# Weight splits of an input projection: the upper part written by ScalarE behind its staging copies, in place of GpSimd

### Which function is being tuned?

```python
h = _rmsnorm(x, W['g_pre_mix'][l])
proj = h @ W['w_in'][l]                       # 1024 -> 7680 columns
qa, fa, ia, ga, qb, kb, vb, uc, gl = jnp.split(proj, _split_points(), axis=-1)
oa, s_new = _hgrn2_chunked(qa, ka, ia, log_f, s0)
ob = _sb_attention(qb, k_all, v_all, W['sb_bias'][l], q_pos, k_pos)
c = jax.nn.silu(_layernorm(_causal_dwconv(u_full, conv_w, conv_b), ln_g, ln_b))
gates = jax.nn.sigmoid(gl.reshape(Bn, T, N_BRANCH, D_MODEL))
m = gates[:, :, 0] * ya + gates[:, :, 1] * yb + gates[:, :, 2] * yc
x = x + _rmsnorm(m @ W['w_o'][l], W['g_post_mix'][l])
ff = jnp.square(jax.nn.relu(_rmsnorm(x, g_pre_ffn) @ W['w_ff1'][l])) @ W['w_ff2'][l]
x = x + _rmsnorm(ff, W['g_post_ffn'][l])
```

### What does the change do?

For the units from the sixth on, the upper part is written by ScalarE (`weight_top`) in place of GpSimd's `tensor_copy`. ScalarE does it for unit u + 2 right after the staging copy of unit u, the one whose slot becomes free; it also waits for the raw weights to land. GpSimd waits for the upper part (`w_hi_set`) and keeps the subtraction (`weight_rest`). The first five units and all later projections are split as before.

```diff
@@ -406,9 +406,20 @@
             over = [(unit_done, p * PER + (u - 1))] if u >= 2 else []
             wait_apart(pool, (w_landed[s], p * (8 * PER) + 16 * (n + 1)), *over)
             pool.tensor_copy(wh[:, s, :, :], raw[:, s, :, :]).then_inc(w_hi_set, 1)
-            pool.wait_ge(w_hi_set, p * PER + (u + 1))
+            weight_rest(pool, u, p)
+
+        def weight_rest(pool, u, p):
+
+            s, n = slot2(u)
+            wait_apart(pool, (w_hi_set, p * PER + (u + 1)))
             pool.tensor_tensor(wl[:, s, :, :], raw[:, s, :, :], wh[:, s, :, :].bitcast(F32),
                                ALU.subtract).then_inc(w_split, 1)
+
+        def weight_top(act, u, p):
+
+            s, n = slot2(u)
+            wait_apart(act, (w_landed[s], p * (8 * PER) + 16 * (n + 1)))
+            act.activation(wh[:, s, :, :], raw[:, s, :, :], ACT.Copy).then_inc(w_hi_set, 1)
 
 
         def load_unit3(sp, v, slot, src, kt):
@@ -871,9 +882,9 @@
                 split_unit2(pool, u, 0)
             with pool.Fori(0, NH - 1) as p:
                 for jj in range(PER):
-                    split_unit2(pool, PRE + jj, p)
+                    weight_rest(pool, PRE + jj, p)
             for jj in range(PER - 1):
-                split_unit2(pool, PRE + jj, NH - 1)
+                weight_rest(pool, PRE + jj, NH - 1)
             with pool.Fori(0, 12) as n:
                 split_unit3(pool, n * 2, 0, n, NH)
                 split_unit3(pool, n * 2 + 1, 1, n, NH)
@@ -1380,6 +1391,10 @@
 
             for u in range(PRE):
                 stage(u, 0, *B_DST[u], b0=3 * (u % 2))
+                if u == PRE - 2:
+                    act.wait_ge(w_hi_set, PRE)
+                if u >= PRE - 2:
+                    weight_top(act, u + 2, 0)
             act.wait_ge(staged.sem, PRE)
             gate_conv()
 
@@ -1396,6 +1411,8 @@
                     stage(PRE + jj, p, A_DST[jj // 2])
                 else:
                     stage(PRE + jj, p, *B_DST[jj - A_UNITS])
+                if more or jj + 2 < units(more):
+                    weight_top(act, PRE + jj + 2, p)
 
             lb = [A(o, 1024) for o in A_L]
             vtok = A(A_VT, 9 * P)
```

### What did one profiled run look like?

How to read it: one execution, slowest core, us unless ns; L and a number is a source line. 1 busy time by engine, 2 the same in 40 slices (tenths; PEclk the granted TensorE clock), 3 DMA queues, 4 the chain that set the end, 5 groups by cost and what they waited for, 6 DMA issues and landing times.

```text
span 2058.1 us, 34033 instructions
## 1 busy us (share of the span) xinstructions
PE 1937.7 (94%) x13470; PEld 1852.9 (90%) x13470; DVE 1432.8 (70%) x1630; ACT 830.4 (40%) x1260; POOL 677.6 (33%) x428
## 2 busy tenths in 40 slices
PE   7999999999999999999999999888999998999967
PEld 5988989889889898989999999778999998999967
DVE  4178775787548783787836751869787868777876
ACT  4136412463224632355234421655545444333322
POOL 2222221222212221212223434124545445555473
PEclk9999999999999999999999999889999999999988
DMA  4231213212141111412264434224444454444224
GB/s 149 54 104 53 63 35 96 96 32 73 46 125 45 50 54 56 127 42 73 85 224 126 125 100 149 74 90 139 149 145 143 149 199 132 151 149 144 85 81 166
DMA packets 215870, 215.03 MB, mean 104 GB/s; under 512 B 18851, under 2 KB 168995, under 8 KB 215715
## 3 DMA queue, kind: packets, MB, share of 16 engines
q1 hardware_dynamic: 215714, 212.86, 31.9%
HBM read 148.81 MB, written 64.01 MB: 103 GB/s over the span
## 4 chain that ended last, share of the span: by engine, by line
PE 67%; DVE 15%; ACT 5%; issue 5%; SPq 4%; DMA 3%; POOL 1%; DVEq 0%; POOLq 0%; ACTq 0%
PE psum L596 31%; PE psum L1266 23%; PE psum L986 2%; PE psum L434 2%; DVE arena L1903 1%; DVE arena L1987 1%; SPq L641 1%; PE psum L965 1%; PE psum L976 1%; PE psum L1019 1%; PE psum L1042 1%; SPq L643 1%; PE psum L934 1%; ACT gate_logits L1371 1%; DVE arena L1971 1%
## 5 line engine op out<-in xcount | busy, mean ns | idle before, releaser
L596 PE MATMUL psum<-h_hi,w_hi 128*128 128x352 f32 x1644 | 367.1, 331 | 18.3 <-DVE h_lo L1839 9.2
L596 PE MATMUL psum<-h_hi,w_lo 128*128 128x352 f32 x1548 | 335.2, 324 | 0.0
L596 PE MATMUL psum<-h_lo,w_hi 128*128 128x352 f32 x1548 | 334.2, 324 | 0.0
L408 POOL CAST w_hi<-w_raw 128x1024 fp32r<-128x1024 f32 x60 | 70.6, 1177 | 776.0 <-PE psum L596 757.8
L596 PEld LDWEIGHTS psum<-h_hi,w_hi 128*128 128x128 f32 x1644 | 275.9, 190 | 38.1 <-issue 24.7
L596 PEld LDWEIGHTS psum<-h_hi,w_lo 128*128 128x128 f32 x1548 | 266.5, 189 | 0.0
L596 PEld LDWEIGHTS psum<-h_lo,w_hi 128*128 128x128 f32 x1548 | 263.8, 189 | 0.0
L1903 DVE SCALAR_TENSOR_TENSOR arena<-arena,conv_w_now 128x1024 f32<-128x1024 f32 x120 | 164.9, 1374 | 2.6
L410 POOL TENSOR_TENSOR w_lo<-w_raw,w_hi 128x1024 fp32r<-128x1024 f32 x60 | 162.5, 2708 | 4.8
L1428 ACT ACTIVATE arena<-psum 128x128 f32<-128x128 f32 (+7 forms) x64 | 41.5, 649 | 138.6 <-PE psum L976 138.6
L1936 DVE TENSOR_TENSOR_SCAN arena<-arena 128x128 f32<-128x128 f32 (+7 forms) x64 | 92.7, 1448 | 2.2
(11 more groups left out here) (427 smaller groups left out, 4929.9 us busy)
## 6 DMA issues: line engine op xcount, KB each, us to landing
w_raw<-in_w_in SPq DMA_DIRECT2D x60, 512.0 KB, 3.9
w_raw<-in_w_ff SPq DMA_DIRECT2D x80, 256.0 KB, 3.9
hid_d<-h_lo_plain SPq DMA_DIRECT2D x14, 1056.0 KB, 4.2
g_d<-gate_logits SPq DMA_DIRECT2D x24, 528.0 KB, 3.0
gates<-g_d SPq DMA_DIRECT2D x24, 528.0 KB, 3.6
x_again<-hid_d SPq DMA_DIRECT2D x46, 264.0 KB, 3.4
h_lo_plain<-hid_d SPq DMA_DIRECT2D x36, 264.0 KB, 3.0
h_hi_plain<-in_w_ff SPq DMA_DIRECT2D x36, 256.0 KB, 5.6
```

Source lines behind the costliest of these rows:

```text
L408: pool.tensor_copy(wh[:, s, :, :], raw[:, s, :, :]).then_inc(w_hi_set, 1)
L596: mm = pe.matmul(ps[:, b0 + g, 0:GW], w[:, k, :], x[:, k, g * GW:(g + 1) * GW], start=(k == 0 and w is w_hi and x is xh), stop=(k == kt - ...
```

### How long did it take before?

| | before |
|---|---|
| median of 3 runs | 2056.62 us (2051.16 to 2057.78) |
| span of the profiled execution | 2058.1 us |
| TensorE busy | 1937.7 us (94%) |
| VectorE busy | 1432.8 us (70%) |
| ScalarE busy | 830.4 us (40%) |
| GpSimd busy | 677.6 us (33%) |
| GpSimd, casts of the input projection (60) | 70.6 us |
| GpSimd, subtractions of the input projection (60) | 162.5 us |

### What was expected?

The prediction took TensorE to bound the kernel, with ScalarE's idle time absorbing most of the added casts. It summed 2056.6 + 4 (attention phase's end) + 1 (level loop) to about 2061 us, range 2054 to 2069 us.

### Did it help?

New time over old: 1.0050, so close to no change.

| | before | after |
|---|---|---|
| median | 2055.9 us (2051.16 to 2057.78) | 2064.13 us (2063.98 to 2066.51) |
| span of the profiled execution | 2058.1 us | 2062.1 us |
| ScalarE busy | 830.4 us | 881.6 us |
| GpSimd busy | 677.6 us | 598.8 us |
| VectorE busy | 1432.8 us | 1409.1 us |

Both medians are of four runs, one of before having been added. The ratio is 1.0050, 95% interval 1.0034 to 1.0065: slower by half a per cent. It is not the quotient of the two medians, which is 1.0040. The profiled execution of before was longer than each of its timed ones (a timed run is some 2 us above its span), so the two spans differ by 4.0 us where the medians differ by 8.2 us; the traces are compared here place by place.

What follows compares the result with a forecast made beforehand.

Steps and rivals of the forecast that it cites:

- one microsecond once in each group, +4 us: End of the attention phase: ScalarE's cast delays the copy TensorE already awaits by the full 1.0 us, in four groups.
- What GpSimd does is not waited for: Weight splitting: TensorE does not wait for GpSimd's cast and subtraction, so making the upper part elsewhere brings TensorE nothing directly.
- +1 us in all: Level loop: GpSimd's subtraction moves to about 525.8 us and stretches the same VectorE instruction, 0 to +0.5 us a group.
- The slower side as forecast: Every wait on ScalarE and VectorE's levels, about 8 places a group, grows by 0.5 us: +16 us, 2071 us; slower 0.36.
- The way to faster: Level waits: VectorE, freed of the casts, shortens them by more than the 4 us, 2053 us; faster held at 0.09.
- within 0.3%: Whole kernel: time after the change within 0.3% of the time before, chance 0.55.
- slower: Whole kernel: ends slower by more than 0.3%, chance 0.36.

### Why was the prediction right, and what it missed?

- **Main cause.** The kernel became slower by 8.2 us (ratio 1.0050) mainly because in each of the four groups one cast of 1.05 us was put on ScalarE between the staging copy of the attention phase's last unit and the copy that TensorE awaits next. TensorE's wait there rose from 1.26 to 2.20 us. With that one cast a group alone on ScalarE the kernel took 2061.36 us against 2054.52 us. With 53 casts on ScalarE, moving this one behind the awaited copy took the kernel from 2062.81 to 2055.24 us, 7.6 us with the same work on every engine.
- **The term "one microsecond once in each group, +4 us"** held as a wait: 4 x 0.94 = 3.8 us. The place and the size were read from the trace of before. As the price of the place it is too small, by the next point.
- **What it missed is what the wait sets off.** The clock granted to TensorE fell to its lower level behind some of the longer waits. In three kernels with a wait of 2.2 us at this place, 7 of 12 such places were followed by matmuls that took 2.44 to 3.56 us in place of 1.97 us, and a group so hit loses 2.1 to 2.5 us instead of 0.9 us. In three kernels with a wait of 1.24 to 1.26 us none of 12 was. Part of it is a dip (a stretch at the lower clock) that would have come elsewhere: the profiled kernel before has three dips in the projection at other places (near 320, 568 and 1050 us) which the kernel after lacks. Counted by stretches of 8 us from 100 to 1125 us with a granted clock below 0.97, the three profiled executions with the short wait have 3, 2 and 2 dips in all, the three with the long wait 3, 3 and 4. Over whole executions the mean granted clock was 0.981 in four runs of after and 0.983 in 27 of before; the difference of 0.002 over 2,060 us is an estimated 4 us. With the 3.8 us of waiting that is 8 us. With the one cast a group alone the clock was 0.981 too, and the same estimate, 8 us, stands against 6.8 us measured. The Trainium skill, "TensorE: Matmul & The Clock Gate", Part 1, "What's actually happening", says that the clock is set by how busy the engine has been recently; these traces agree: the clock fell behind none of 12 short waits and behind 7 of 12 longer ones.
- **"What GpSimd does is not waited for"** was wrong in one place. TensorE does not wait for it, but SyncE does: the load of the eighth unit's weights waits for the split of the sixth, and 32 loads of cache pages of the first group stand behind it in the same queue. The split came 0.9 us later, the last page was issued 0.8 us later, and TensorE's wait for it went from 1.33 to 2.23 us. With the sixth and seventh units given back to GpSimd that wait was 1.15 us; with only the one cast a group moved behind the awaited copy, the pages as late as in the kernel after, it was 1.67 us. The first of these moved the time by 1.3 us, which is not resolved, so what this place costs is not shown.
- **The level loop, "+1 us in all",** came out at +0.6 us of waiting (13.8 against 13.2 us), but not by the way told, so the figure is luck. The prediction named one VectorE instruction that a later subtraction would stretch as much or more. The subtraction met it again (2.10 us in place of its usual 0.70 us), but stretched it less than before (2.90 us): it now takes 2.39 us and no longer 3.25 us, and ends 4.53 us behind the start of the staging copy in place of 4.81 us. TensorE's waits there fell by 1.1 us in all. They rose by 1.7 us behind an earlier level, which the prediction did not name, since the exponential stands behind a cast there too. The Trainium skill, "GPSIMD Engine Reference", section 1 (Specifications), states that GpSimd's SBUF interfaces are shared with VectorE, with contention for VectorE instructions of two SBUF inputs; this instruction has two in the kernel's text, and the trace agrees (2.90 us under GpSimd's subtraction, 0.70 us without).
- **The slower side as forecast,** many waits growing by half a microsecond each, is not what happened. With 53 of 55 casts on ScalarE, the sixth and seventh units back on GpSimd and the one cast a group placed behind the awaited copy, the kernel took 2055.24 us against 2054.52 us, ratio 1.0011 (1.0001 to 1.0022). ScalarE's idle time absorbs nearly all of the rest; what remains is about 0.1%, and its place is open.
- **The way to faster,** VectorE freed of the casts, gave nothing: VectorE's busy time fell by 24 us, and TensorE's waits on it did not shrink in sum.
- **The number.** The predicted 2061 us lay 3 us under the measured 2064.13 us and inside the range. The change itself was forecast at +5 us and measured at +8.2 us, and "within 0.3%", held likeliest at 0.55, did not come: the ratio is 1.0050, and "slower" had been held at 0.36. The direction, the place and the wait were right; the clock's share, an estimated 4 us, had no term.

### What carries over to other kernels?

Work that is moved to an engine with idle time costs nothing only if it is put into the idle time: look at each place for what the engine does next and who stands waiting for it. One instruction of order, in four places, was worth 7.6 us here. When a split or a copy gets later, follow every semaphore that hangs on it, also those of the DMA queue, since what stands behind the delayed load moves too. Where TensorE is the limit, count a lengthened wait at more than its length, since the clock can fall behind it.

### What did the runs show of the hardware?

In this surrounding the granted clock fell behind none of 12 waits of TensorE of 1.24 to 1.26 us, and behind 7 of 12 of 2.20 us. It was not the same group each time: one kernel's groups one and two were hit, another's one, three and four. At the page wait, five waits of 1.15 to 1.67 us were followed by full speed and the one of 2.23 us was not. The times may spread by it: with the one cast alone they lie between 2054.22 and 2065.69 us at mean granted clocks of 0.978 to 0.984, against 2049.33 to 2057.7 us and 0.980 to 0.985 for the kernel before.

Beside GpSimd's subtraction VectorE's instruction was not slowed in proportion; its end hung on the end of the subtraction. The instruction of the levels (512 or 528 elements, two inputs) met a subtraction in 16 places of the two profiled kernels and ended 0.54 to 0.58 us behind the subtraction's end in every one, where it takes 0.68 to 0.70 us alone. It took 2.90 us with a subtraction ending at 528.42 us, and 2.10 us with one ending at 533.77 us. So what counts in such a meeting is when GpSimd's instruction ends.

A cast of 1.05 us on ScalarE moved the next instruction there by 0.94 to 0.95 us, since each started before the one ahead had ended.
